# Output product of a gated MLA and pooling mixer as a third phase, with tokens as weights and one Strassen level over pairs of token tiles

### What does this kernel compute?

```python
y_att = (o * jax.nn.silu(z_att)) @ w_o_att          # o = o_lat @ w_uv per head, 8 heads x 128
y_pool = (p * jax.nn.silu(z_pool)) @ w_o_pool       # pooling branch, width 512
merged = jax.nn.sigmoid(g_att) * y_att + jax.nn.sigmoid(g_pool) * y_pool
x = x + merged @ w_out                              # 2056 x 1024 by 1024 x 1024
y = rmsnorm(x, g_final)
```

### What was edited?

The chunk loop keeps OA and OP only, first all 8 OA tiles and then the 4 OP tiles; the merged result goes to memory (`mg`). The value steps of the next chunk come at units 14 to 23 of the 24 of a chunk. GpSimd makes four combinations of quarters of `w_out`; the seven blocks that the Strassen form needs are split and kept in SBUF (28 pieces of 128 x 512, `moved`). A third phase then takes the tokens in 8 groups of two tiles of 128: `merged` is loaded back, four combinations are made on GpSimd, and seven row blocks are split (`kept`) and used as weights, against `moved` with 512 columns, seven products of 12 matmuls in a group. Results come with tokens on partitions and are joined to `x` by ScalarE copies and VectorE sums. The 8 sample tokens follow as 60 matmuls with 8 weight columns. The diff, cut:

```diff
-    order = []
-    for pair in range(KD // 2):
-        order += [("OA", 2 * pair), ("OA", 2 * pair + 1), ("OP", pair)]
-    return order + [("WO", n) for n in range(KD)]
+    return [("OA", n) for n in range(KD)] + [("OP", pair) for pair in range(KD // 2)]
...
+def join_order():
+    steps = [(0, 1), (0, 2), (0, 6), (0, 5), (0, 7)]
+    for g in range(1, GROUPS_C):
+        steps += [(g, 1), (g - 1, 4), (g - 1, 3), (g, 2), (g, 6), (g, 5), (g, 7)]
+    last = GROUPS_C - 1
+    return steps + [(GROUPS_C, 1), (last, 4), (last, 3), (GROUPS_C, 2)]
+JOIN = join_order()
+JOIN_SLOT = {step: n for n, step in enumerate(JOIN)}
+MOVED = (("w_quarters", 0), ("w_quarters", 2), ("w_moved", 1), ("w_moved", 0), ("w_moved", 2), ("w_moved", 3),
+         ("w_quarters", 3))
+MOVED_OF = {1: 0, 2: 1, 6: 2, 5: 3, 7: 4, 4: 5, 3: 6}
+KEPT_OF = {1: 0, 2: 1, 4: 2, 5: 3, 6: 4, 7: 5, 3: 6}
...
-    return tile_slot(c - 1, 8 + step, 1)
+    return unit_slot(c - 1, UV_AT + step)
...
-        mrg = at(t_at[1], "mrg", [P, 2, KD, T], f32r)
-        yt = [at(t_at[1] + 8 * KD * T + n * token_row, f"yt{n}", [P, T]) for n in range(2)]
-        y = at(two_at[1], "y", [P, NSUB, D])
...
+        moved = [at(first, f"moved{n}", [P, 2, HALF], f32r) for n, first in enumerate(wide_at)]
+        quarters = at(wide_at[0], "quarters", [P, 4, HALF])
+        changed = at(wide_at[2], "changed", [P, 4, HALF])
...
+        kept = [[[at(kept_at[2 * i + a], f"kept0_{i}_{a}", [P, 7, P], f32r) for a in range(2)] for i in range(HD)],
+                [[at(t_at[0] + (2 * i + a) * 3584, f"kept1_{i}_{a}", [P, 7, P], f32r) for a in range(2)]
+                 for i in range(HD)]]
...
+        LOAD_SP = {unit_slot(c, 10 + n if n < 4 else 16 + n): (c, n) for c in range(NC) for n in range(KD)}
+        STORE_M = {unit_slot(c, 20 + n): (c, n) for c in range(NC) for n in range(KD)}
...
+        LOAD_MOVED = {unit_slot(2, 4) + 4 * m: m for m in range(16)}
+        LOAD_MOVED |= {unit_slot(NC - 1, 17) + 2 * m: 16 + m for m in range(4)}
+        SPLIT_MOVED = {unit_slot(2, 4) + 4 * m: m for m in range(16)} | {unit_slot(NC - 1, 19 + 2 * m): 16 + m for m in range(2)}
+        LOAD_STAGED = {unit_slot(NC - 1, 10 + i): i for i in range(HD)}
+        SPLIT_STAGED = {unit_slot(NC - 1, 13 + 2 * i): i for i in range(HD)}
+        JOIN_MOVED = {(0, 1): (20,), (0, 2): (21, 22), (0, 6): (23, 24), (0, 5): (25, 26), (0, 7): (27,)}
+        JOIN_STAGED = {(0, 1): (0, 1), (0, 2): (2,), (0, 6): (3,)}
+        for g in range(1, GROUPS_C - 1):
+            JOIN_STAGED |= {(g - 1, 3): (0, 1), (g, 2): (2,), (g, 6): (3,)}
...
+            def store_m(c, n):
+                sp.wait_ge(m_ok, c * KD + n + 1)
+                sp.wait_ge(m_out[n % 4], M_BASE[n % 4] + 16 * (2 * c + n // 4))
+                sp.dma_start(io["mg"][:, n, c * T:c * T + T], saf[n][:, :]).then_inc(m_out[n % 4], 16)
...
+            def load_staged(q, i):
+                n = HD * q + i
+                if n >= 2:
+                    sp.wait_ge(kept_ok, KEPT_BASE + (n - 1 if n < HD else max(n - 2, HD)))
+                if n >= 2:
+                    sp.wait_ge(staged_in[n % 2], STAGED_BASE + 48 * (n // 2))
+                st, first, sem_ = staged_row(n), q * TWO, staged_in[n % 2]
+                sp.dma_start(st[:, 0, :], io["mg"][:, i, first + P:first + TWO]).then_inc(sem_, 16)
+                sp.dma_start(st[:, 1, :], io["mg"][:, i, first:first + P]).then_inc(sem_, 16)
+                sp.dma_start(st[:, 2:4, :].rearrange("p t n -> p (t n)"), io["mg"][:, HD + i, first:first + TWO]
+                             ).then_inc(sem_, 16)
...
+            def high_staged(q, i):
+                n = HD * q + i
+                act.wait_ge(t_ok, TURN_BASE + 4 * n + 4)
+                act.activation(kept[q % 2][i][0][:, :, :], staged_row(n)[:, 1:8, :], ACT.Copy).then_inc(kept_hi, 1)
+            def squares(q):
+                act.wait_ge(added, add_join[q, 3])
+                if q >= 2:
+                    act.wait_ge(rinv_ok, 3 * (q - 1))
+                for t in range(2):
+                    for part in range(2):
+                        n = 4 * q + 2 * t + part
+                        wait(act, ss_ok, n - 2)
+                        act.activation(bank[JUNK_BANK[n % 3]][:, :], y[q % 2][t][:, part * HALF:part * HALF + HALF], ACT.Square,
...
-                        if kind == "WO" and a == 1:
-                            wait(act, turned_ok, c * KD + n - 1)
-                            act.activation(yt[n % 2][:, :], bank[LAST_BANK[n % 2]][:, 0:T], ACT.Copy).then_inc(yt_sb, 1)
...
+                    if p == 1:
+                        act.wait_ge(*((added, add_join[g - 1, 7]) if g else (m_ok, NC * KD)))
+                        act.activation(p1c[:, :], bank[A_BANK[g % 2]][:, :], ACT.Copy).then_inc(evicted, 1)
...
+            def change(k):
+                pool.wait_ge(quarters_in, H_BASE + 16 * k + 16)
+                if k:
+                    pool.wait_ge(changed_out, H_BASE + 16 * k)
+                of, to, before = quarters, changed, added_t + 4 * k
+                pool.tensor_tensor(to[:, 0, :], of[:, 1, :], of[:, 0, :], ALU.subtract).then_inc(t_ok, 1)
+                pool.tensor_tensor(to[:, 2, :], of[:, 3, :], of[:, 1, :], ALU.subtract).then_inc(t_ok, 1)
+                pool.wait_ge(t_ok, before + 1)
+                pool.tensor_tensor(to[:, 1, :], of[:, 3, :], to[:, 0, :], ALU.subtract).then_inc(t_ok, 1)
+                pool.wait_ge(t_ok, before + 3)
+                pool.tensor_tensor(to[:, 3, :], of[:, 2, :], to[:, 1, :], ALU.subtract).then_inc(t_ok, 1)
+            def staged_sums(q, i):
+                n = HD * q + i
+                st, before = staged_row(n), TURN_BASE + 4 * n
+                pool.wait_ge(staged_in[n % 2], STAGED_BASE + 48 * (n // 2 + 1))
+                pool.tensor_tensor(st[:, 4, :], st[:, 0, :], st[:, 3, :], ALU.add).then_inc(t_ok, 1)
+                pool.tensor_tensor(st[:, 6, :], st[:, 1, :], st[:, 0, :], ALU.subtract).then_inc(t_ok, 1)
+                pool.wait_ge(t_ok, before + 1)
+                pool.tensor_tensor(st[:, 5, :], st[:, 4, :], st[:, 1, :], ALU.subtract).then_inc(t_ok, 1)
+                pool.wait_ge(t_ok, before + 3)
+                pool.tensor_tensor(st[:, 7, :], st[:, 2, :], st[:, 5, :], ALU.subtract).then_inc(t_ok, 1)
...
-                def add_output(n):
-                    dve.wait_ge(turned_ok, c * KD + n + 1)
-                    dve.wait_ge(x_in, 16 * NSUB * (c + 1))
-                    cols, turned = slice(n * P, n * P + P), bank[TURN_BANK[n % 2]]
-                    dve.tensor_tensor(y[:, 0:WHOLE, cols], y[:, 0:WHOLE, cols],
-                                      turned[:, 0:WHOLE * P].rearrange("p (s d) -> p s d", s=WHOLE), ALU.add)
-                    dve.tensor_tensor(y[0:REST, WHOLE, cols], y[0:REST, WHOLE, cols],
-                                      turned[0:REST, WHOLE * P:WHOLE * P + P], ALU.add).then_inc(y_add, 1)
...
+                elif p == 2:
+                    dve.wait_ge(evicted, evict_join[g, 1])
+                    dve.tensor_tensor(p1c[:, :], p1c[:, :], bank[C_BANK][:, :], ALU.add).then_inc(added, 1)
+                elif p == 5:
+                    dve.wait_ge(x_in, 32 * g + 32)
+                    dve.wait_ge(added, add_join[g, 2])
+                    dve.tensor_tensor(quarter(g, 0, 0), quarter(g, 0, 0), p1c[:, :], ALU.add).then_inc(added, 1)
+                elif p == 7:
+                    dve.wait_ge(evicted, evict_join[g, 7])
+                    dve.tensor_tensor(p1c[:, :], p1c[:, :], b_bank, ALU.add).then_inc(added, 1)
+                    dve.wait_ge(added, add_join[g, 7] - 1)
+                    dve.tensor_tensor(quarter(g, 1, 1), quarter(g, 1, 1), p1c[:, :], ALU.add).then_inc(added, 1)
+                elif p == 4:
+                    dve.tensor_tensor(quarter(g, 1, 0), quarter(g, 1, 0), a_bank, ALU.add).then_inc(added, 1)
+                elif p == 3:
+                    dve.tensor_tensor(u2c[:, :], u2c[:, :], b_bank, ALU.add).then_inc(added, 1)
+                    dve.wait_ge(added, add_join[g, 3] - 1)
+                    dve.tensor_tensor(quarter(g, 0, 1), quarter(g, 0, 1), u2c[:, :], ALU.add).then_inc(added, 1)
+                for i in JOIN_STAGED.get((g, p), ()):
+                    low_staged(pair_of(g, p), i)
+                for m in JOIN_MOVED.get((g, p), ()):
+                    low_moved(m)
+                if (g, p) == (GROUPS_C - 1, 7):
+                    dve.wait_ge(kept_hi, KEPT_BASE + HD * GROUPS_C + 1)
+                    split(dve, tail[:, 1, :, :], tail_f[:, :, :], tail[:, 0, :, :]).then_inc(kept_ok, 1)
+                if p == 6 and 2 <= g < GROUPS_C:
+                    scale(g - 2)
...
-            def turn_output(c, n):
-                pe.wait_ge(yt_sb, c * KD + n + 1)
-                wait(pe, y_add, c * KD + n - 1)
-                for b, rows in enumerate(BLOCKS):
```

(252 more changed lines are left out.)

300 lines of the change are left out of this document (157 added, 143 removed).

### Where does the old version spend its time?

How to read it: one execution, slowest core, us unless ns; L and a number is a source line. 1 busy time by engine, 2 the same in 40 slices (tenths; PEclk the granted TensorE clock), 3 DMA queues, 4 the chain that set the end, 5 groups by cost and what they waited for, 6 DMA issues and landing times.

```text
span 2082.0 us, 37816 instructions
## 1 busy us (share of the span) xinstructions
PE 2024.8 (97%) x13465; PEld 1889.6 (91%) x13465; DVE 1519.7 (73%) x3302; ACT 1155.2 (55%) x2324; POOL 429.0 (21%) x511
## 2 busy tenths in 40 slices
PE   6999999999999999999999999999999999999997
PEld 5999888888888888699999999999999999999997
DVE  7786888888888776578668668757765766767664
ACT  4446766556555555556665666665664444444443
POOL 4444354333200101123013003102100101011100
PEclk9999999999999999999999999999999999999999
DMA  9876565444211023367776776786887657666653
GB/s 303 267 232 184 132 188 160 121 124 142 73 56 31 12 116 122 112 190 238 235 224 220 246 227 202 255 246 191 268 283 242 211 188 237 204 215 218 196 186 106
DMA packets 266989, 385.41 MB, mean 185 GB/s; under 512 B 31596, under 2 KB 132852, under 8 KB 265772
## 3 DMA queue, kind: packets, MB, share of 16 engines
q1 hardware_dynamic: 261012, 362.67, 56.4%
q0 software_dynamic: 2304, 12.58, 1.6%
q10 hardware_dynamic: 3488, 7.75, 1.2%
HBM read 296.81 MB, written 86.34 MB: 184 GB/s over the span
## 4 chain that ended last, share of the span: by engine, by line
PE 43%; DVE 7%; issue 3%; DMA 2%; ACT 2%; SPq 1%; POOL 0%; ACTq 0%; DVEq 0%; POOLq 0%
PE b_ps L131 42%; DVE d_wr L93 3%; DMA d_olf<-out_olat 1%; ACT d_wr L1348 1%; PE b_ps L2418 1%; DVE d_pool L93 0%; DMA d_ws<-in_w_pairs 0%; DVE d_pooled L2305 0%; DVE d_c L2290 0%; DMA d_ws<-out_w_sums 0%; DVE d_out L2249 0%; DVE d_ht L93 0%; DVE d_cm L2283 0%; DVE d_out L2255 0%; DVE d_gat L93 0%
## 5 line engine op out<-in xcount | busy, mean ns | idle before, releaser
L93 DVE TENSOR_TENSOR d_wr<-d_ws,d_wr 128x512 fp32r<-128x512 f32 x648 | 475.5, 739 | 276.4 <-ACT d_wr L1348 270.3
L1348 ACT ACTIVATE d_wr<-d_ws 128x512 fp32r<-128x512 f32 x648 | 401.1, 628 | 301.2 <-PE b_ps L131 296.7
L131 PE MATMUL b_ps<-d_ht,d_wr 128*128 128x258 f32 x3072 | 398.5, 284 | 7.4 <-DVE d_wr L93 6.0
L131 PEld LDWEIGHTS b_ps<-d_ht,d_wr 128*128 128x128 f32 x3072 | 380.1, 189 | 13.8 <-DVE d_wr L93 12.4
L759 PE MATMUL b_ps<-kt,k_qs 128*128 128x512 f32 (+2 forms) x1520 | 337.8, 371 | 1.2 <-DVE b_p L1147 1.1
L759 PEld LDWEIGHTS b_ps<-kt,k_qs 128*128 128x128 f32 x1520 | 265.4, 188 | 48.3 <-DVE b_p L1147 3.7
L131 PE MATMUL b_ps<-d_hb,d_wr 128*128 128x258 f32 x2304 | 303.1, 284 | 6.2 <-DVE d_wr L93 4.6
L131 PEld LDWEIGHTS b_ps<-d_hb,d_wr 128*128 128x128 f32 x2304 | 287.6, 189 | 9.5 <-DVE d_wr L93 7.4
L1101 ACT ACTIVATE b_pt<-b_ps 128x512 fp32r<-128x512 f32 x272 | 158.3, 597 | 167.1 <-PE b_ps L1207 113.4
L93 DVE TENSOR_TENSOR b_pt<-b_ps,b_pt 128x512 fp32r<-128x512 f32 x272 | 183.1, 689 | 85.9 <-ACT b_pt L1101 84.1
L1207 PE MATMUL b_ps<-b_pt,kv 128*128 128x512 f32 x816 | 227.8, 408 | 0.0
(11 more groups left out here) (235 smaller groups left out, 2434.2 us busy)
## 6 DMA issues: line engine op xcount, KB each, us to landing
d_ws<-out_w_sums SPq DMA_DIRECT2D x256, 256.0 KB, 3.5
d_ws<-in_w_last SPq DMA_DIRECT2D x200, 256.0 KB, 2.9
d_ws<-in_w_pairs SPq DMA_DIRECT2D x192, 256.0 KB, 3.1
b_quarters<-in_w_pairs SPq DMA_DIRECT2D x16, 1024.0 KB, 7.6
out_w_sums<-b_sums SPq DMA_DIRECT2D x16, 1024.0 KB, 10.0
out_q<-a_qout SPq DMA_DIRECT2D x32, 384.0 KB, 3.7
d_hf<-out_ht SPq DMA_DIRECT2D x32, 258.0 KB, 3.5
out_zs<-d_out SPq DMA_DIRECT2D x32, 258.0 KB, 4.4
```

Of the source, the lines that this page charges most:

```text
L93: return e.tensor_tensor(low, source, high.bitcast(f32), ALU.subtract)
L131: mm = pe.matmul(out, stationary(a, k), moving(b, k), start=first and k == 0 and a + b == 0, stop=last and k == depth - 1 and a == 1, skip ...
L1348: act.activation(ahead["wr"][s % WR][:, 0, :, :], ahead["ws"][s % WS][:, :, :], ACT.Copy).then_inc(ahead["w_hi"], 1)
```

### How long did it take before?

| | |
|---|---|
| measured, 3 runs | median 2087.68 us (2082.17 to 2088.91) |
| the profiled execution: own time, span | 2083.85 us, 2082.0 us |
| TensorE busy, matmuls | 2024.8 us, 97% |
| VectorE busy | 1519.7 us, 73% |
| ScalarE busy | 1155.2 us, 55% |
| GpSimd busy | 429.0 us, 21% |
| chunk phase, about 1573 to 2072 us: matmuls on `mrg`, `gat`, `gpl` | 189.8, 184.5, 93.6 us |
| the same, transposes of the output | 19.7 + 10.9 us |

### What did the forecast say?

TensorE was taken to bound the kernel from the merge phase on. Terms: -26 (matmuls) + 8 (VectorE behind) + 5 (third phase's start) - 4 (small gaps) = -17 us, giving 2070 us, between 2052 and 2086.

### Faster or slower?

Change in run time: +4.1%.

The kernel after takes 2172.24 us (median of 4 runs, 2165.91 to 2173.46) against 2086.69 us before; the ratio is 1.0407, 95% interval 1.038 to 1.0434. The forecast was 2070 us, faster. The profiled execution has a span of 2171.1 us (2082.0 before) and a mean granted TensorE clock of 0.972.

What follows compares the result with a forecast made beforehand.

Steps and rivals of the forecast that it cites:

- 172 us of matmuls: Third phase on TensorE: 672 matmuls of 512 columns at 235 ns, 158 us, and 14 us for the sample-token tail.
- 5 us of waiting at its start: Third phase's start: token sums and last blocks come through load, GpSimd, ScalarE and VectorE, costing perhaps 5 us.
- hidden: Third phase: the seven joins, about 12 us on VectorE for 20 us of TensorE, were to stay hidden.
- The case in which the forecast itself came out slower: 512-column matmuls at 249 ns or more and VectorE and third-phase-start stalls of 30 us, not 13: about 2095 us; slower: 0.08.
- The price of a 512-column matmul: Third phase on TensorE: taken as 235 ns, between 232 ns carried on from narrower matmuls and 249 ns in attention.
- the forecast had 26: TensorE: output-product blocks with transposes, 198 us, replaced by 172 us of new matmuls, 26 us less.
- the 8 us forecast: Chunks: VectorE falls behind over eight pooling units, so the next chunk waits for the last gated tile, some 2 us four times.
- 4 had been counted: Present output tiles: some 4 us lost in small gaps, to be won back by the change.

### Why was the prediction wrong?

The third phase was forecast at 172 us of matmuls and 5 us of waiting at its start, with the joins of the seven products of each group "hidden" because VectorE has about 12 us of work for 20 us of TensorE. It lasted 2164.3 - 1893.1 = 271.2 us. The whole was forecast 17 us faster and came out 85 us slower. The case in which the forecast itself came out slower (about 2095 us, with matmuls at 249 ns and 30 us of stalls at the start and from VectorE) was not what happened either: the matmuls cost 234 ns, and most of the stalls lay elsewhere.

- **The main cause, which the forecast did not have at all.** In each group from the third on, the residual `x` was loaded only after the product whose join adds to it, into a buffer whose old content had just been scaled and stored. VectorE, in program order, stood at that join; ScalarE's copy of product 7 stood behind VectorE, and the next product on TensorE behind ScalarE. Five waits made 55.6 us and a sixth, at the eight sample tokens, 10.1 us (there TensorE stood at VectorE's split of the sample tokens, which follows the last group's join). With scaling, store and load moved three to five products forward, and GpSimd's norm made earlier so that the scaling can start, the kernel took 2096.14 us in place of 2172.24 us: 76 of the 85 us lost. With the load put only ahead of nine other issues of the same queue it took 2158.62 us: four waits shrank from some 11.7 to 8.1 us. A sum of busy time per group (12 us for 20 us) says that the work fits; it says nothing of when a load is issued. The failed step is this "stay hidden", taken from the busy time and not from the order of waits in the new program, which stood in the diff. "Issue the DMA early, do compute, wait on its semaphore late" is a rule of the Trainium skill, in the page DMA: Bandwidth & Descriptors, section Rules for kernel authors. The measurements agree: the same load costs up to 12 us of waiting when issued late, and none when issued before product 2.

- **The clock as a multiplier.** Behind a wait of 12 us the granted clock was 0.50 for 5 us (1.2 GHz), and 12 matmuls passed where 21 do at 2.4 GHz: 2.2 us lost. Behind the six long waits together it was 12.9 us (1.5 to 2.6 us each). Over the phase, 271.2 - 732 x 0.2338 - 82.2 us of waits leaves 18 us of this: 12.9 us behind the six waits, and nearly all of the rest behind the two at the start. The Trainium skill (TensorE: Matmul & The Clock Gate, section HAM oscillation — how this bites in real kernels) describes such waits on a DMA that take the array back to half its rate, so that a wait costs more than its length; the trace agrees.

- **The price of a 512-column matmul was right.** Forecast 235 ns, measured 233 to 234 ns (480 in 112.16 us). So replacing 960 matmuls and 160 transposes by 732 matmuls is worth about 27 us of TensorE's time (198 against 171 us; the forecast had 26), once they run without waits.

- **The start of the third phase was sized too small.** Forecast 5 us, measured 12.8 + 3.4 us and, with the early residual, the same again. With the splits of the second group's weight blocks and of the last eight matrix pieces put behind ScalarE's copy, and the loads of those pieces one product later, the kernel took 2094.44 us, the same as without: the waits only changed place (4.7, 5.9 and 4.5 us). The weight blocks of the second group and the last eight matrix pieces start on their way only when the chunks have ended (their first loads are issued at 1898, the phase began at 1893). In the chain of work that ends last from 1893 to 1935 us in the kernel with the early residual, 38% of the time is loads of token blocks and matrix pieces; the program has two buffers for the pieces, and each load waits for the split of the piece two before it. No run took this away: that it is the cause is read from the trace and not shown.

- **The chunk phase lost 28 us and not 8.** The waits for the last gated tile were 7.5 us over four chunks, close to the 8 us forecast, but that is in part luck. The forecast had VectorE fall behind over eight units, with 3.0 to 3.3 us of work against 2.83 us on TensorE. In the trace VectorE's five operations overlap a little and a unit takes 2.71 us. VectorE gets about 1.7 us behind in the first two or three units, and then keeps pace (waits of 1.5 us in two chunks) or falls back further where it also splits a matrix piece, once for 1.27 us (2.3 us in the other two). Not forecast were 5.0 us in the last chunk, where the chain goes through ScalarE, which stood at a matrix piece still being loaded, 4.3 us for the value operand, and 11 us of lower clock and small gaps. These come from the trace; no run took them away alone. The chunk phase with the output tiles had taken 497.5 us where its pure work is 487.3 us, so about 10 us of loss was there already; 4 had been counted.

The sum closes: 317.2 + 271.2 - 497.5 = 90.9 us more up to the last matmul, a start 2.3 us later, and 4.2 us less from the last matmul to the end, 89.0 us, against 2171.1 - 2082.0 = 89.1 us. These are spans of single profiled executions. With the main cause away the change is still 0.37% slower (ratio 1.0037, 1.0021 to 1.0053): the waits and the lower clock at the start and in the chunks (19 and 5 us, 18 and 11 us) outweigh the 27 us gained and the 10 us that the chunk phase had lost before.

### What carries over to other kernels?

When a stage is rebuilt, follow one buffer around: last use, store, landing, load, first use, and ask at which step of the program each is issued. With two buffers and a read that comes late in the step, the load must be issued before the product whose result it meets, and the scaling and the store earlier still. Busy time per group shows only whether that can fit. And price a wait of TensorE of several microseconds with the half clock behind it (here 2.2 us more on 12).

### What did the runs show that was not expected?

- Nine issues of token blocks ahead of the residual take 5.0 us of the queue, but with them out of the way the load was issued only 2.6 us sooner (5.3 in place of 7.9 us after the scaling began), since the queue then waits for the store to land.
- Matmuls whose weights have 8 columns take as long as those with 128: in the kernel with the early residual, 36 of them in 8.49 us (236 ns each) against 480 in 112.16 us (234 ns).
- At the start of the third phase, splits put behind the copy that TensorE waits for gained next to nothing: 16.6 us of waits became 15.1 us in three places, and the time stayed the same (2094.44 against 2096.14 us).
